# Masks in three pieces on GpSimd, a predicated copy in the block inverse, and gate scans by chunk

### What is the reference?

```python
def gated_delta_rule(q, k, v, g, beta, s0):
    ...
    m = jnp.eye(c) + jnp.where(strict, beta[..., :, None] * kk * gamma, 0.0)
    sol = lax.linalg.triangular_solve(m, rhs, left_side=True, lower=True, unit_diagonal=True)
...
forget = lb + (1.0 - lb) * jax.nn.sigmoid(c_f)
def hgrn2_recurrence(q, k, v, log_f, s0):    # k = 1 - forget, log_f = log(forget)
    ...
    def step(s, inp):
        bc = jnp.cumsum(lf_c, axis=2)
        ...
        s = jnp.exp(b_last)[..., None] * s + jnp.einsum('bhjd,bhjv->bhdv', k_c * jnp.exp(b_last - bc), v_c)
```

### What does the change do?

The masks are built in three parts of the schedule, after the first, second and third projection of v. ScalarE writes the identity into Y ahead of the blocks of the inverse; a predicated copy then puts the masked matrix over it, and the zeros of XT come from GpSimd. The keep product of the gates goes from VectorE to GpSimd. The scans become four tasks, one for a chunk, placed between the first parts of the q projection, and each state update waits for its own chunk. The waits on HGRN2's scans and on XT's zeros are moved with them.

```diff
-            task(f"H{c}{ph}", [("hg", c, ph)], pe, rest, (last,) + (z if c == OWN and ph == "v" else ()))
+            scan = (("hg_prep", 5 + c),) if ph == ("v" if c == OWN else "kd") else ()
+            task(f"H{c}{ph}", [("hg", c, ph)], pe, rest, (last,) + scan + (z if c == OWN and ph == "v" else ()))
...
-    out += period("v", 1, [("l2", 2), ("hg_prep", 1)], [("l2sq", 3), ("memsq", 0)] + silu("v", 0))
-    out += period("v", 2, [("l2", 3), ("memsq", 1)], silu("v", 1) + [("l2ln",)])
+    out += period("v", 1, [("l2", 2), ("hg_prep", 1)], [("consts", 3), ("l2sq", 3), ("memsq", 0)] + silu("v", 0))
+    out += period("v", 2, [("l2", 3), ("memsq", 1)], [("consts", 4)] + silu("v", 1) + [("l2ln",)])
...
+    q = q[:1] + [("hg_prep", 5)] + q[1:2] + [("hg_prep", 6)] + q[2:3] + [("hg_prep", 7)] + q[3:4] + [("hg_prep", 8)] + q[4:]
...
@@ TensorE, inverse, phase T6
+                    pe.wait_ge(*pool_.at(0, "zero"))
@@ VectorE, hg_prep
                     v.tensor_scalar(ckT[:], ckT[:], -1.0, 1.0, ALU.mult, ALU.add).then_inc(*hgp_dve.did(1, "k"))
-                    v.tensor_tensor(cbT[:], cbT[:], over(keepT[:], 2), ALU.mult).then_inc(*hgp_dve.did(1, "lk"))
-                    settle(hgp_dve)
+                if part > 4:
+                    c = part - 5
+                    v.wait_ge(*hgp_pool.at(1, "lk"))
                     for i in range(2):
-                        for c in range(TILES):
-                            b = cbT[:, i, c * P:(c + 1) * P]
-                            v.tensor_tensor_scan(b, ones[:], b, 0.0, ALU.mult, ALU.add).then_inc(*hgp_dve.did(1, f"b{i}_{c}"))
+                        b = cbT[:, i, c * P:(c + 1) * P]
+                        v.tensor_tensor_scan(b, ones[:], b, 0.0, ALU.mult, ALU.add).then_inc(*hgp_dve.did(1, f"b{i}_{c}"))
@@ VectorE, inverse, phase c
                     settle(dve)
-                    v.memset(t["XT"][q32(0), :, q32(1)], 0.0)
-                    v.tensor_tensor(t["Y"], t["LT"], over(lev32[:, 0, :], ALL), ALU.mult).then_inc(*dve.did(0, "l0"))
-                    settle(dve)
-                    v.tensor_tensor(t["Y"], t["Y"], over(ident32[:], ALL), ALU.add).then_inc(*dve.did(0, "y0"))
+                    v.copy_predicated(t["Y"], over(lev32[:, 0, :].bitcast(U32), ALL), t["LT"]).then_inc(*dve.did(0, "y0"))
@@ ScalarE, inverse, phase c
+                    act.wait_ge(const_ready, CONSTS)
+                    f(t["Y"], over(ident32[:], ALL), ACT.Copy).then_inc(*mine.did(0, "one"))
@@ ScalarE, hg, phase kd
-                        act.wait_ge(*hgp_dve.at(1, f"b1_{TILES - 1}"))
+                        act.wait_ge(*hgp_dve.at(1, f"b1_{c}"))
@@ GpSimd, consts
-                else:
-                    levels()
+                elif part == 2:
+                    link(pool.memset(lev[:], 0.0))
+                    level(0)
+                    level(1)
+                elif part == 3:
+                    for l in range(2, LEVELS):
+                        level(l)
+                else:
+                    small_levels()
...
+            def hg_prep(part):
+                if part == 3:
+                    pool.wait_ge(*hgp_act.at(1, "lf"))
+                    pool.wait_ge(keep_loaded, 16 * 3)
+                    pool.tensor_tensor(cbT[:], cbT[:], over(keepT[:], 2), ALU.mult).then_inc(*hgp_pool.did(1, "lk"))
@@ GpSimd, inverse, phase c
                     level(1)
+                    pool.memset(t["XT"][q32(0), :, q32(1)], 0.0).then_inc(*mine.did(0, "zero"))
```

More of the change, by code:

```diff
@@ L316, in schedule @@
     g, take = G_OF[("q", 0)], [[("take", G_OF[(kind, 0)])] for kind in ("bg_cq", "z", "c_g")]
-    fill += q[:2] + [("mem", 0), ("mem", 1), ("mem_split", 0)] + q[2:4] + [("mem", 2), ("mem", 3), ("mem_split", 1)] + q[4:6] + [("mem", 4), ("mem", 5), ("mem_split", 2)] + q[6:]
+    q = q[:1] + [("hg_prep", 5)] + q[1:2] + [("hg_prep", 6)] + q[2:3] + [("hg_prep", 7)] + q[3:4] + [("hg_prep", 8)] + q[4:]
+    fill += q[:4] + [("mem", 0), ("mem", 1), ("mem_split", 0)] + q[4:8] + [("mem", 2), ("mem", 3), ("mem_split", 1)] + q[8:10] + [("mem", 4), ("mem", 5), ("mem_split", 2)] + q[10:]
     fill += turned("q")[0] + [("mem", 6), ("mem", 7), ("mem_split", 3)] + bg[:2] + [("turn", g)] + bg[2:4] + [("tap", g, 0)] + bg[4:5] + [("tap", g, 1)] + bg[5:6]
@@ L738, in build @@
         inv_pe = [Steps(sem(f"inv_pe{h}"), [(0, inverse_phases()[1:])]) for h in range(2)]
-        inv_act = [Steps(sem(f"inv_act{h}"), [(0, ["lt"] + [f"t{l}" for l in range(1, SMALL)] + ["t5", "yd", "y12", "t6"])]) for h in range(2)]
-        inv_dve = [Steps(sem(f"inv_dve{h}"), [(0, ["lt", "l0", "y0", "x0"] + [x + str(l) for l in range(1, SMALL) for x in "xy"]
+        inv_act = [Steps(sem(f"inv_act{h}"), [(0, ["one", "lt"] + [f"t{l}" for l in range(1, SMALL)] + ["t5", "yd", "y12", "t6"])]) for h in range(2)]
+        inv_dve = [Steps(sem(f"inv_dve{h}"), [(0, ["lt", "y0", "x0"] + [x + str(l) for l in range(1, SMALL) for x in "xy"]
                                                + ["xd", "x21", "y6"])]) for h in range(2)]
-        inv_pool = [Steps(sem(f"inv_pool{h}"), [(0, [f"B{l}" for l in range(1, SMALL)])]) for h in range(2)]
+        inv_pool = [Steps(sem(f"inv_pool{h}"), [(0, ["B1", "zero"] + [f"B{l}" for l in range(2, SMALL)])]) for h in range(2)]
         hg_oz = Steps(sem("hg_oz"), [(OWN, ["oz"])])
         hgp_dve = Steps(sem("hgp_dve"), [(0, ["e0", "rec", "sm", "lb", "oml", "q", "v"]),
-                                         (1, ["f", "k", "lk"] + [f"b{i}_{c}" for i in range(2) for c in range(TILES)])])
+                                         (1, ["f", "k"] + [f"b{i}_{c}" for c in range(TILES) for i in range(2)])])
+        hgp_pool = Steps(sem("hgp_pool"), [(1, ["lk"])])
         hgp_act = Steps(sem("hgp_act"), [(0, ["e"]), (1, ["lf"])])
@@ L2277, in turning, with level, small_levels @@
                 link(select(turn_q[:, INJ - N0 - PRE:INJ - N0], ALU.not_equal, 1.0, -N, [[-1, PRE]], 1))
[L2278 to L2287, removed]
+            def level(l):
+                s = 1 << l
+                w = lev[:, l, :].rearrange("p (b h r) -> p b h r", h=2, r=s)[:, :, 1, :]
+                nb = P // (2 * s)
+                link(pool.memset(w, 1.0))
+                link(select(w, ALU.is_ge, 0.0, 0, [[-2 * s, nb], [0, s]], 1))
+                link(select(w, ALU.is_ge, 0.0, s - 1, [[2 * s, nb], [0, s]], -1))
+            def small_levels():
                 for b in range(B32):
@@ L2396, in _ @@
             handlers = {"last": last, "start": start, "consts": consts, "post": post,
-                        "store_states": store_states, "own": own, "rg": rg, "gda": gda, "inv": inv, "gdn": gdn, "hg": hg, "low": split_low, "mem_split": mem_split, "late": late}
+                        "store_states": store_states, "own": own, "hg_prep": hg_prep, "rg": rg, "gda": gda, "inv": inv, "gdn": gdn, "hg": hg, "low": split_low, "mem_split": mem_split, "late": late}
             for what, *args in SCHED:
```

### What does the profiler show before the change?

How to read it: one execution, slowest core, us unless ns; L and a number is a source line. 1 busy time by engine, 2 the same in 40 slices (tenths; PEclk the granted TensorE clock), 3 DMA queues, 4 the chain that set the end, 5 groups by cost and what they waited for, 6 DMA issues and landing times.

```text
span 406.7 us, 10818 instructions; the slowest of 8 cores (404.4 to 406.7 us)
## 1 busy us (share of the span) xinstructions
PE 381.5 (94%) x4578; PEld 281.0 (69%) x4578; DVE 211.2 (52%) x538; ACT 176.7 (43%) x362; POOL 131.9 (32%) x152
## 2 busy tenths in 40 slices
PE   2999999989988999998899989999999999999995
PEld 2677786768864567766688777676766777677673
DVE  0487889874878328657375222212321665575201
ACT  4655579698662752485815444062113110111021
POOL 2265497894421340019555966100000000000000
PEclk9999999999989899999999999999999999999998
DMA  7997713124003232369443999799999999999301
GB/s 221 300 330 222 220 52 103 53 64 143 2 2 90 74 121 90 106 187 317 170 156 84 294 330 333 232 334 315 336 346 330 312 330 341 339 321 315 116 3 39
DMA packets 23995, 82.08 MB, mean 202 GB/s; under 512 B 3270, under 2 KB 4326, under 8 KB 23820
## 3 DMA queue, kind: packets, MB, share of 16 engines
q1 hardware_dynamic: 22950, 78.56, 60.5%
q0 software_dynamic: 784, 2.82, 1.9%
q10 hardware_dynamic: 214, 0.03, 0.0%
HBM read 78.50 MB, written 2.89 MB: 200 GB/s over the span
## 4 chain that ended last, share of the span: by engine, by line
PE 74%; DVE 11%; POOL 6%; ACT 3%; issue 3%; DMA 3%; ACTq 0%; SPq 0%; DVEq 0%; POOLq 0%
PE pg L833 58%; PE pm L833 11%; POOL t_WL L2233 2%; DMA t_more_raw<-in_weights_dram 2%; PE pg L945 2%; POOL t_lev L2244 1%; DMA t_kvT<-in_x_dram 1%; DVE t_XL L1308 1%; PE pm L1131 1%; DVE pg L1356 1%; ACT t_tmp L1821 1%; PE pm L1055 1%; DVE t_past L1295 1%; DVE t_past L1297 1%; POOL t_lev L2289 1%
## 5 line engine op out<-in xcount | busy, mean ns | idle before, releaser
L2233 POOL TENSOR_TENSOR t_WL<-t_raw,t_WH 128x512 fp32r<-128x512 f32 (+1 forms) x30 | 55.3, 1860 | 41.2 <-ACT t_WH L1821 40.9
L833 PE MATMUL pg<-t_more_raw,t_xw 128*32 128x128 f32 (+1 forms) x1056 | 62.2, 311 | 0.0
L833 PEld LDWEIGHTS pg<-t_more_raw,t_xw 128*32 128x32 f32 (+1 forms) x1056 | 42.4, 119 | 15.8 <-issue 5.2
L833 PE MATMUL pg<-t_XH,t_WH 128*128 128x512 f32 (+1 forms) x120 | 49.8, 415 | 2.4 <-POOL t_WL L2233 1.4
L833 PE MATMUL pg<-t_WH,t_XH 128*128 128x512 f32 x128 | 45.1, 412 | 3.8 <-DVE t_Kn L1325 1.9
L833 PE MATMUL pg<-t_XL,t_WH 128*128 128x512 f32 (+1 forms) x120 | 47.1, 392 | 0.0
L833 PE MATMUL pg<-t_XH,t_WL 128*128 128x512 f32 x112 | 43.9, 392 | 0.0
L2394 POOL TENSOR_TENSOR t_yrow<-t_x_pk,t_w_final 128x384 f32<-128x384 f32 x1 | 1.0, 998 | 130.6 <-ACT t_yrow L1821 130.6
L1821 ACT ACT_TABLE_LOAD x27 | 34.6, 1283 | 1.7 <-PEq L2521 1.3
L833 PEld LDWEIGHTS pg<-t_WH,t_XH 128*128 128x128 f32 x128 | 24.1, 188 | 10.7 <-issue 4.8
L833 PE MATMUL pg<-t_raw,t_XO 128*80 128x512 f32 (+1 forms) x64 | 29.3, 558 | 0.0
(11 more groups left out here) (328 smaller groups left out, 685.3 us busy)
## 6 DMA issues: line engine op xcount, KB each, us to landing
t_more_raw<-in_weights_dram SPq DMA_DIRECT2D x86, 512.0 KB, 15.6
t_raw<-in_weights_dram SPq DMA_DIRECT2D x48, 512.0 KB, 5.3
t_kvT<-in_x_dram SPq DMA_DIRECT2D x4, 512.0 KB, 6.8
t_tmp<-in_mem_prompt_dram SPq DMA_DIRECT2D x1, 1024.0 KB, 11.8
t_memT<-in_mem_cols_dram SPq DMA_DIRECT2D x1, 1024.0 KB, 14.9
t_Kn<-in_cache_mem_k_dram SPq DMA_DIRECT2D x1, 1024.0 KB, 7.9
t_Vn<-in_cache_mem_v_dram SPq DMA_DIRECT2D x1, 1024.0 KB, 8.4
out_dram<-t_Kn POOLq DMA_DIRECT2D x1, 1024.0 KB, 11.5
```

The costliest lines, as they stand in the source:

```text
L833: return pe.matmul(out, lhsT, rhs, start=start, stop=stop, skip_group_check=within)
L2233: q = pool.tensor_tensor(low_of(n)[:, m], buffer(n)[:, m], high_of(n)[:, m].bitcast(F32), ALU.subtract)
```

### What were the times without the change?

| what | us |
|---|---|
| time, median of 3 runs (lowest, highest) | 410.37 (409.91, 410.67) |
| span of the profiled execution, slowest core | 406.7 |
| TensorE busy | 381.5 (94% of the span) |
| VectorE busy | 211.2 (52%) |
| ScalarE busy | 176.7 (43%) |
| GpSimd busy | 131.9 (32%) |
| GpSimd builds the masks, without a break | from 70.2 to 84.7 |
| TensorE busy in 60 to 90 us | 28.25 of 30 |
| TensorE busy in 110 to 135 us | 21.38 of 25, granted clock 0.86 |
| TensorE busy in 135 to 174 us | 39.00 of 39, granted clock 1.00 |

### What was expected?

TensorE, busy for 94% of the span, was taken to bound the kernel, so only its gaps could be saved: 1.4, about 1.0 and 1.8 us sum to 4.2 us, giving 406.2 us, between 402.5 and 409.2.

### What happened to the run time?

Change in run time: -0.9%.

The kernel took 406.69 us (median of 4 runs, 406.33 to 407.27) against 410.51 us for the kernel before in the same comparison: a ratio of 0.991, with a 95% interval from 0.9894 to 0.9926, or 3.8 us less.

A forecast was written before the change was run, and what follows sets the result against it.

The forecast's parts named there:

- a steadier clock: Between 110 and 135 us: a steadier clock could add to the forecast gain; no size was counted.
- The first term: TensorE's wait for a low weight part on GpSimd, behind the mask building: pieces remove it, the whole 1.4 us counted.
- The second term: TensorE's 1.6 us wait for the transpose giving the inverse its first operand: predicated copy replaces three operations, about 1.0 us left.
- The third term: TensorE's wait for VectorE's addition behind keep product and seven scans: addition starts over 3 us sooner, 1.8 us counted.
- The forecast's sentence on the other side: Scans too late for state updates, or GpSimd's product delaying decay masks: 2 us gaps, about 412 us; slower given 0.10.
- The end moves along: Later stages should move along, since weight loads wait for buffers that TensorE frees; no separate size given.

### Why the prediction came out near, and which step failed

The forecast was 406.2 us, from a sum of 4.2 us; measured were 406.69 us and 3.8 us less. Three parts of the change made the gain, each with at least what the forecast counted for it: the masks in pieces 1.6 us, the scans by chunk 1.9 us, the new start of the inverse 1.3 to 1.4 us. One part lost: the keep product on GpSimd took 1.4 us back. That the time came out near all the same is in part luck, since the terms that were counted too low and a steadier clock, which was not counted, made up for part of this loss.

**The first term, the masks.** Of the 3.6 us that the mean core gained behind its start, 1.6 us come from the mask building. Before, GpSimd built all masks in one block of 14.5 us, and TensorE waited 1.4 us for a low weight part behind it. The forecast counted these 1.4 us. In three pieces the wait was gone, and the stretch of TensorE's work around it (30 to 98 us) became 1.6 us shorter. With the masks alone put back in one piece the kernel took 408.09 us (ratio to the kernel before 0.994, with the whole change 0.991), and that stretch was 67.8 us on every core, as before, against 66.2 us. A core's span averaged 404.2 us over eleven executions with the masks in one piece, and 402.6 us over four with the whole change. This part is shown, and it carries through whole.

The other 2.0 us lie in the stretch from 98 to 168 us. Read on cores at full clock and without the pauses that the trace puts down to issue, it took, in us:

| start of the inverse | keep product on VectorE, scans in one block | keep product on VectorE, scans by chunk | keep product on GpSimd, scans by chunk |
|---|---|---|---|
| old | 69.0 (the kernel before, one core) | 67.1 to 67.2 | 66.7 to 67.1 |
| new | 67.7 to 67.8 | 65.7 to 65.9 | 67.1 to 67.2 (the whole change) |

**The second term, the start of the inverse.** The forecast counted 1.0 us: the copy would take 0.4 us, ScalarE's identity another 0.4. The copy took 0.45 us, the identity 0.40, and TensorE's wait there fell from 1.6 to 0.5 us. The step held: with the keep product on VectorE the new start shortened the stretch by 1.3 to 1.4 us, whichever way the scans went.

**The third term, the scans.** The forecast counted 1.8 us for TensorE's wait behind VectorE's keep product and scans, which the scans by chunk and the product on GpSimd together were to remove. That wait went away. The scans by chunk alone were enough: with the product still on VectorE they shortened the stretch by 1.9 us, with either start of the inverse.

**The step that failed** is that the sum put the keep product on GpSimd at nothing. The second and third terms, 2.8 us in all, do add: with the new start and the scans by chunk, and the product on VectorE, the stretch took 65.8 us, 3.2 us less than before, and the kernel 405.98 us. With the product on GpSimd it took 67.2 us, only 1.8 us less than before.

A new gap of 1.6 us stands at the first addition of the inverse. The product takes 2.39 us on GpSimd (about 3 us were forecast) and runs just when VectorE has four gate subtractions ahead of that addition; the first of them took 1.76 us instead of 0.3 to 0.85, and ended with the product. With the product alone put back on VectorE the four subtractions took 2.43 us instead of 3.80, and the new gap was gone. Started later on GpSimd, the product met the last of the four instead, which then took 2.38 us and again ended with it. The trace agrees here with the Trainium skill, "SBUF — State Buffer", section "Who interferes with whom": VectorE and GpSimd share a pair of SBUF ports, tensor_scalar is named among the operations with a mode that takes it, and whoever issues first holds the pair for the whole instruction. The forecast's sentence on the other side did name GpSimd's product as the danger, but for the decay masks on GpSimd itself and not for VectorE; the masks did run behind the product, but no wait of TensorE ends on them.

**With the old start the product's place hardly mattered.** With the old start of the inverse and the product on GpSimd the stretch took 66.7 to 67.1 us, about 0.3 us less than with the whole change. There too the first subtraction was held, for 1.36 us, and the first addition started 19.6 us behind the start of the stretch, against 19.9 us with the new start: as long as the product stood in the way, the new start only let TensorE wait longer. With the whole gate part put back the stretch took 67.7 us, so next to the new start the gate part as it was built is worth 0.5 us: 1.9 us for the scans, less 1.4 us for the product.

**What the sum did not hold.** The forecast mentioned a steadier clock without counting it. A dip is a part of the stretch at 1.2 GHz: in the kernel before, the 4.1 us behind the gap that ended at 112.9 us had a granted clock of 0.67, a mixture of 1.2 and 2.4 GHz. Seven of eight cores had a mean clock below 1.00 over the stretch before, four after; in the kernel after, those four took 1.3 to 1.6 us longer than the others, pauses left out. On the mean of eight cores that gave back about 0.5 us, and pauses that the trace puts down to issue took about 0.4 us. So the mean gain of 1.99 us there is roughly 1.8 + 0.5 - 0.4. One execution of eight cores is little to rest a clock on; the split is an estimate from these rows. Over 27 executions of the kernel before the mean core had a granted clock of 0.992 over the whole span, and over four of the kernel after 0.997, where the two profiled ones have 0.994 and 0.996, so the steadier clock is likely worth more than these 0.5 us.

**The end moves along.** The forecast said that later stages follow, since weight loads wait for buffers that TensorE frees. From 168 us to the end the cores took 237.48 us before and 237.52 us after.

### What carries over to other kernels?

Put a low-priority block of a side engine in pieces between the small jobs that the main engine waits for: this was 1.6 us of the gain, and it came through whole. Before moving an operation to GpSimd, look at what VectorE runs in those very microseconds and who waits behind it; a free engine is not a free moment. Price a move on the engine that takes the work as well as on the one that is relieved: here the scans by chunk brought the gain alone, and the move that came with them took back as much as the new start of the inverse had gained. Shortening the work ahead of a blocked instruction only lets it wait longer.

### What did the runs show of the hardware?

A VectorE subtraction on 128x128 float32 took 0.27 us at its shortest, with GpSimd idle. It took 1.36, 1.76 and 2.38 us beside one GpSimd product of 2.3 to 2.4 us, met 1.1 us, 0.7 us and 0.05 us after the product's start; each time it ended within 0.1 us of the product's end. Even beside GpSimd's short products (0.7 us each) most of these subtractions took about 0.76 us. The keep product itself, with both inputs in SBUF, took 1.2 us on VectorE with GpSimd idle and 1.7 to 2.1 us beside GpSimd's products.

In the eight small products of a state update TensorE paused between the second and the third, for up to 2.0 us or not at all in the same kernel on different cores (the keep product on VectorE, new start); the trace names no instruction that it waited for. With the old start of the inverse as well every core paused, for 1.3 to 2.6 us. What causes it stays open. It matters for the reading of small differences: on the slowest core a pause and a clock dip together are as large as the parts of this change.
